# Second attention: scores, values and transposes of three heads issued behind the same tile

### Which function is being tuned?

```python
u = rms_norm(h, attn_pre_norm)
proj = u @ w_in        # q, k, v, x_lru, g_lru, gate_attn, gate_lru: 1024 columns each
q, k = partial_rope(q), partial_rope(k)
# 256 tokens are one block, so the attention is plain causal attention in each head
p = softmax(where(key <= query, q @ k.T * 128 ** -0.5, -1e30))
attn = p @ v
y_attn = attn @ w_branch_attn
xc = causal_depthwise_conv(x_lru)
hl = rg_lru(xc)
y_lru = (hl * gelu(g_lru)) @ w_branch_lru
mix = (sigmoid(gate_attn) * y_attn + sigmoid(gate_lru) * y_lru) @ w_out
```

### What was edited?

The values of head i move from behind tile 38 + 3i to behind tile 39 + 3i, except for the last head, whose values stay behind tile 59. The transposes of head i move from behind tile 37 + 3i to behind tile 36 + 3i. So behind tiles 36, 39, ... 54 TensorE does the scores of one head, the values of the head before the last scored and the transposes of the one between, in this order, and the two tiles that follow have nothing behind them. ScalarE's copies and VectorE's low part of the output move with them. The masks, exponentials and normalisation stay where they are.

```diff
--- before.py
+++ after.py
@@ -391,6 +391,15 @@
             i, odd = divmod(r - HEAD_AT, 3)
             return i if not odd and 0 <= i < HEADS2 else None
 
+        def turned_head(r):
+
+            return head_of(r - 3)
+
+        def valued_head(r):
+
+            early, last = head_of(r - 6), head_of(r - 5)
+            return last if last == HEADS2 - 1 else early if early != HEADS2 - 1 else None
+
         def repeat(eng, count, body):
 
             if count >= 3:
@@ -910,10 +919,10 @@
             def beside(r):
                 if head_of(r) is not None:
                     scores2(head_of(r))
-                if head_of(r - 4) is not None:
-                    turn2(head_of(r - 4))
-                if head_of(r - 5) is not None:
-                    values2(head_of(r - 5))
+                if valued_head(r) is not None:
+                    values2(valued_head(r))
+                if turned_head(r) is not None:
+                    turn2(turned_head(r))
 
             first_body("x2", xa, NORM["pre2"], split_lo, SPLIT["pre2"], STAIR)
             for r in range(4, AT["ba"]):
@@ -1380,12 +1389,12 @@
                     act.activation(xl[:, half, 0:TOK], xl[:, half, 0:TOK], ACT.Sqrt).then_inc(mult_ready, 1)
                     if r == AT["v2"] + 17:
                         act.preload_act_table_set("exp_and_others")
-                if head_of(r - 5) is not None:
-                    i = head_of(r - 5)
+                if valued_head(r) is not None:
+                    i = valued_head(r)
                     act.wait_ge(att_out, PAIRS1 + i + 1)
                     act.activation(xa[:, i, 0, :], bank[OUT][:, 0:TOK], ACT.Copy).then_inc(att_hi, 1)
-                if head_of(r - 4) is not None:
-                    copy_turned(head_of(r - 4), pt2)
+                if turned_head(r) is not None:
+                    copy_turned(turned_head(r), pt2)
                 if head_of(r - 1) is not None:
                     exps(head_of(r - 1), sc2, pr2)
                 if r == AT["v2"] + 28:
```

### What does the profiler show before the change?

One profiled execution on the slowest core, in us unless ns is written; L12 is line 12 of the kernel. 1 busy time (PEld: TensorE's weight loads), 2 busy tenths in 40 slices (PEclk: granted clock), 3 DMA queues, 4 the chain that ended last, 5 costly groups with the idle time before them and its releaser, 6 DMA issues.

```text
span 976.9 us, 20204 instructions
## 1 busy us (share of the span) xinstructions
PE 970.0 (99%) x7208; PEld 908.3 (93%) x7208; DVE 696.7 (71%) x1046; ACT 589.4 (60%) x1050; POOL 268.8 (28%) x241
## 2 busy tenths in 40 slices
PE   9999999999999999999999999999999999999998
PEld 7999999999998899999999899889989989998887
DVE  7987866665668778666565799987867877664443
ACT  7556755554557767545554578968585577664332
POOL 2431233220102223223210146542031546441000
PEclk9999999999999999999999999999999999999999
DMA  9785555655543245555455554654444536556531
GB/s 334 257 312 189 190 210 177 209 170 192 205 172 130 88 135 211 198 189 200 166 204 205 174 177 167 216 178 166 171 146 169 205 130 218 205 179 207 182 130 43
DMA packets 37713, 180.94 MB, mean 185 GB/s; under 512 B 3472, under 2 KB 7824, under 8 KB 19984
## 3 DMA queue, kind: packets, MB, share of 16 engines
q1 hardware_dynamic: 37504, 179.99, 52.8%
q10 hardware_dynamic: 144, 0.08, 0.0%
HBM read 179.01 MB, written 1.05 MB: 184 GB/s over the span
## 4 chain that ended last, share of the span: by engine, by line
PE 97%; ACT 1%; DVE 1%; POOL 1%; DMA 1%; issue 0%; SPq 0%; POOLq 0%; DVEq 0%
PE bank L524 20%; PE bank L520 17%; PE bank L522 17%; PE bank L497 9%; PE bank L518 7%; PE bank L495 6%; PE bank L561 4%; PE bank L562 4%; PE bank L560 4%; PE bank L505 2%; PE bank L504 2%; PE bank L773 1%; PE bank L648 1%; DMA x<-in_x 1%; PE bank L757 1%; PE bank L787 0%
## 5 line engine op out<-in xcount | busy, mean ns | idle before, releaser
L1556 DVE TENSOR_TENSOR wlo<-raw,whi 128x1024 fp32r<-128x1024 f32 (+1 forms) x289 | 354.1, 1225 | 147.9 <-ACT whi L1031 146.9
L1031 ACT ACTIVATE whi<-raw 128x1024 fp32r<-128x1024 f32 (+2 forms) x289 | 302.1, 1046 | 202.0 <-PE bank L524 195.4
L524 PE MATMUL bank<-xa,wlo 128*128 128x256 f32 x1200 | 242.3, 277 | 0.0
L520 PE MATMUL bank<-xa,whi 128*128 128x256 f32 x904 | 227.3, 276 | 0.0
L522 PE MATMUL bank<-xa,whi 128*128 128x256 f32 x904 | 227.1, 276 | 0.0
L524 PEld LDWEIGHTS bank<-xa,wlo 128*128 128x128 f32 x1200 | 191.6, 188 | 9.0
L520 PEld LDWEIGHTS bank<-xa,whi 128*128 128x128 f32 x904 | 169.7, 188 | 0.0
L522 PEld LDWEIGHTS bank<-xa,whi 128*128 128x128 f32 x904 | 169.7, 188 | 0.0
L2152 POOL TENSOR_TENSOR gate<-act,rbc 128x256 f32<-128x256 f32 x44 | 68.9, 1567 | 158.2 <-ACT act L1196 153.0
L518 PE MATMUL bank<-xa,whi 128*128 128x512 f32 x296 | 98.9, 402 | 0.6 <-POOL wlo L2264 0.5
L520 PE MATMUL bank<-ghid,whi 128*128 128x256 f32 x352 | 88.5, 276 | 0.0
(11 more groups left out here) (247 smaller groups left out, 1873.4 us busy)
## 6 DMA issues: line engine op xcount, KB each, us to landing
raw<-in_stream SPq DMA_DIRECT2D x137, 1024.0 KB, 4.8
raw<-in_stream SPq DMA_DIRECT2D x42, 512.0 KB, 5.0
raw<-in_stream SPq DMA_DIRECT2D x8, 768.0 KB, 4.2
bias<-in_bias SPq DMA_DIRECT2D x1, 3072.0 KB, 11.5
raw<-in_stream SPq DMA_DIRECT2D x8, 256.0 KB, 5.7
x<-in_x SPq DMA_DIRECT2D x4, 256.0 KB, 5.6
out<-x SPq DMA_DIRECT2D x3, 256.0 KB, 2.2
cons<-in_cons SPq DMA_DIRECT2D x1, 576.0 KB, 8.9
```

What stands on the lines that cost most here:

```text
L520: pe.matmul(narrow, whi[:, slot, at + i, :], X[:, k, 0, :], start=first and i == 0, stop=False)
L524: ins = pe.matmul(narrow, wlo[:, slot, at + i, :], X[:, k, 0, :], start=False, stop=last and i == len(tiles) - 1)
L1031: act.activation(whi[:, p, 0:kts, :].rearrange("p k m -> p (k m)"), src, ACT.Copy)\
L1556: dve.tensor_tensor(wlo[:, p, 0:kts, :].rearrange("p k m -> p (k m)"), src, whi[:, p, 0:kts, :].rearrange("p k m -> p (k m)").bitcast(F32) ...
```

### How long did it take before?

| | before |
|---|---|
| time, median of 3 runs (lowest to highest) | 978.49 us (978.38 to 978.63) |
| profiled execution, its own time | 978.66 us |
| its span | 976.9 us |
| TensorE matmul busy | 970.0 us (99%) |
| TensorE weight load busy | 908.3 us (93%) |
| VectorE busy | 696.7 us (71%) |
| ScalarE busy | 589.4 us (60%) |
| GpSimd busy | 268.8 us (28%) |
| chain that ended last | TensorE 97% |
| granted TensorE clock | full in all 40 slices |

### What did the forecast say?

The prediction took TensorE, always busy in the stretch with the second attention, to set the time. It summed 978.49 us + 1.3 us (head 0's wait) - 0.7 us (grouping) = 979.1 us, range 977.7 to 980.2 us.

### Did it help?

The kernel needs nearly the same time, 0.14% more.

| | before | changed |
|---|---|---|
| time, median of 22 runs (lowest to highest) | 978.57 us (978.26 to 979.73) | 980.25 us (978.95 to 981.17) |
| ratio to the kernel before, 95% interval | | 1.0014 (1.0008 to 1.0020) |
| span of the profiled execution | 976.9 us | 978.2 us |
| TensorE matmul busy | 970.0 us | 970.0 us |
| VectorE busy | 696.7 us | 697.4 us |

The changed kernel is slower by 1.7 us by the medians, by 0.14% in the paired ratio. TensorE is busy for the same 970.0 us, so what was lost is standing still. The runs also spread more: 2.2 us from lowest to highest, where all but one run of the kernel before lie within 0.8 us. The spans, from the first to the last instruction of a run, say this more surely, since some long times do not lie inside them (the run of 981.17 us has a span of 978.2 us).

The account below looks back on a forecast made before the run.

Parts of the forecast that it names:

- head 0's transposes wait for its normalising: Behind head 1's scores: TensorE stands still about 1.3 us until VectorE ends head 0's probabilities, and nothing behind takes it back.
- The saving by grouping: At the groups of small matmuls: standing together saves 0.1 us for each of about 7 full groups, 0.7 us, at most 2 us.
- The tail is as before: End of the second attention: the last head's values stay at their tile, so the sum held no cost there.
- The rival: At the groups: each change of kind costs all it seems to, grouping gives over 2 us, kernel 977.6 us; no separate chance.

### Why was the prediction right, and where its sum was short?

**The main cause: head 0's transposes wait for its normalising.** The change sends them behind the same tile as head 1's scores, with no values ahead of them, while VectorE is still busy with the value banks, the next weights and the normalising. I foretold a wait of about 1.3 us; the trace shows 1.23 us. Moved alone in the kernel before, these transposes made it 1.23 us slower (979.93 against 978.70 us, ratio 1.0014, interval 1.0004 to 1.0023). Put back alone in the changed kernel, they took away the whole loss (978.18 against 978.70 us for the kernel before). That is 2.07 us under the changed kernel, more than the wait, because most of the loss at the end, told below, went with it. TensorE is busy for 99% of the span and nothing behind the wait took it back, so it is in the end time. That part was right in place, cause and size.

**The saving by grouping was sized too high.** In the kernel before I read 0.4 us a head from the first wide matmuls behind a small group (1.05 or 0.94 us against 0.85 us), took part of it for a cost of changing between kinds of matmul, and put the saving at 0.7 us. With only the middle groups left, the stretch from head 1's scores to the branch product became 0.32 us shorter and the time 0.55 us less (978.15 against 978.70 us, with an interval of the ratio of 0.9985 to 1.0003 that doesn't exclude nothing at all). The scores need 0.66 us whether a tile or another small matmul follows; 0.19 us of this is hidden in the first wide matmuls of a tile that follows. A whole group takes 1.57 us and leaves 0.10 us to the next tile, 1.67 us; the three pieces apart took 0.47, 0.25 and 0.59 us and left 0.20, 0.09 and 0.09 us, 1.69 us. Standing together saves about 0.02 us there; the rest of the 0.05 us a group lies in the pace of the tiles, and what sets that is open.

**"The tail is as before" was the step that failed.** The sum put the end of the attention at nothing. The last head's values did stay where they were, but the values of the head before moved one tile later. ScalarE's copy of them, at 712.51 us in the kernel before, comes at 717.88 us, behind the activation of a whole gate, and VectorE's low part follows at 719.28 us, in the time of GpSimd's eight products. VectorE's weight operations beside these products took 1.35 to 1.44 us in the kernel before and 1.34 to 1.83 us in the changed one; the longest stands ahead of the last head's low part, and the branch product's eighth piece, which needs that low part, came 3.19 instead of 2.81 us after the tile's start. When GpSimd's products began only after the low part, these operations all took 1.23 us, the eighth piece came after 2.60 us, and the kernel lay 0.68 instead of 1.68 us above the kernel before. Its spans reached over 0.5 us (977.2 to 977.7) instead of 1.6 (977.2 to 978.8). With the end put back instead (head 6's values and head 7's transposes at their old tiles), the kernel lay 0.88 us above, and its spans reached over 0.8 us. Of the 1.0 us that holding the products back gave by the medians, the traces place 0.59 us at this meeting and 0.25 us ahead of the products' start, where they can't be the cause; that part is open.

How the two engines meet seems to vary from run to run, and this would be why the changed kernel's runs spread. With head 0 put back and this end kept, a trace of one of the quicker runs shows 1.23 us for the same operation, beside the products too, and the spans reach from 975.8 to 977.2 us. No trace of a slower run of that kernel exists to confirm it. The Trainium skill, "SBUF — State Buffer", section "Who interferes with whom", states that a VectorE instruction with two SBUF inputs contends with a GpSimd instruction that reads SBUF, and that whichever comes second is blocked for the other's whole length. The traces agree: both operations here have two SBUF inputs, VectorE's grew by up to 0.60 us, and GpSimd's products in the changed kernel took 0.74 us as a rule and 1.72 us at the longest (1.73 us in the kernel before; spans on GpSimd are rough):

```profile
L2255 POOL TENSOR_TENSOR xc<-xc,g x8: 734/738/1723, 716.8 to 723.7; 128x256 f32<-128x256 f32 x8
```

**The sum.** I had 1.3 less 0.7, so 979.1 us in a range of 977.7 to 980.2. The parts measured are 1.2 us for head 0, 0.55 us less by the groups, and 0.8 to 1.0 us for the end in the changed kernel (1.68 us above the kernel before, against 0.88 us with the end put back and 0.68 us with the products held back). Together that is 1.5 to 1.7 us, against 1.68 us by the medians. The intervals of these parts are about 0.9 us to either side, so their sizes are less sure than their places in the traces. By the medians the end cost only 0.03 and 0.27 us where head 0 had not been moved. A delay of 1.2 us ahead of it seems to make the unlucky meeting more frequent, but that is only inferred from the times. The forecast net loss was 0.6 us and the measured one nearly three times that: the main wait was foretold to 0.1 us, and two smaller terms, the saving and the end, were off in the same direction. A slower kernel within 0.2% was foretold and came true; the time itself, 980.25 us, lies 1.15 us above my likeliest one and 0.05 us over the top of the range, while the paired ratio of 1.0014 on the 978.49 us from which I started gives 979.86 us.

**The rival** was that each change of kind costs all it seems to and grouping gives over 2 us. The kernel with only the middle groups speaks against it: it is 0.55 us faster.

**What stays open.** Head 0's two normalising steps took 0.56 and 0.84 us, where those of the later heads take 0.29 and 0.35 us, and GpSimd's products stood beside them until 646.3 us in the kernel before. The difference is 0.76 us, and 0.74 us in the changed kernel (0.55 and 0.83 us), so it could be that much of the 1.23 us wait. The Trainium skill, "SBUF — State Buffer", section "Who interferes with whom", says that a `tensor_scalar` can contend with GpSimd too, when its operands let it run in a mode that uses both ports. The lengths agree with it, but a kernel with these products elsewhere wasn't tried.

### What carries over to other kernels?

Before small work is moved earlier on an engine that is never idle, look up for each item, the first and the last above all, when its input is ready: the transposes of the heads in the middle had values in front of them as padding, those of the first head had none, and this one item cost more than all the groups gave. A longer first matmul behind another kind isn't a cost of changing until the small matmuls have been timed standing next to each other. And a move on TensorE moves the helpers' operations too: look at what stands beside them on GpSimd at the new place, since spans that reach over 1.6 us from run to run, where the kernel before has 0.8 us, can be a sign of two engines meeting. Holding one of the two back is the way to find out.

### What did the runs show of the hardware?

A VectorE subtraction of 128x1024 with both inputs in SBUF takes 1.23 us alone. Beside GpSimd's 128x256 products it took 1.23 to 1.83 us, as the two happened to fall; a product of GpSimd took 0.74 us and up to 1.72 us in the changed kernel. With the two side by side the changed kernel's spans reached over 1.6 us, and over 0.5 us with the products held back, at a full granted clock. Holding GpSimd back by more than 7 us made the kernel 1.0 us faster by the medians; none of TensorE's waits in that trace is for these products.

From start to start, a float32 matmul of the scores or values takes 0.22 us of TensorE at 128x128 and 0.44 us at 128x256 (each is two records in the trace). In front of the wide matmuls of a tile up to 0.2 us of this shows up as a longer first group of wide matmuls, so that the sum is the same.
